# Hybrid conv-retention-MoE block: token loads ahead of the weights, idle products on TensorE, the router on the residual

## What was changed

- The two token tiles are the first loads of the queue, each with a semaphore of its own; the meta tokens and the mixer's norm weights follow, then the weights. Biases and tables, which ScalarE issued, are issued by the weights' queue behind the sixth unit.
- TensorE starts with 18 products of the identity matrix with itself, into a bank that nothing reads, and has 10 more behind the token transposes; the parameter transposes come behind those of the first token tile.
- ScalarE copies the first token tile before any weights and has one weight copy (not four) ahead of the other token copies; VectorE's low parts are reordered alike. The first bias split comes later.
- `norm_ffn_w` is multiplied into the router's weights, and the residual itself is transposed for the router, not the weighted residual. The last mixer group has the first rank product inside it; the second token tile's transposes are drawn apart, the gathers are cut in halves, five idle products are put between, and the products that count each expert's tokens move behind the token sum.

The diff, with little of its context:

```diff
-TAP0, LNW, LNB, BCO, GNW = 0, 256, 264, 272, 280
-NPAR = 296
+TAP0, LNW, LNB, BCO, GNW, FNW = 0, 256, 264, 272, 280, 296
+NPAR = 304
...
-        x_in, meta_in, wmb_in = sem("x_in"), sem("meta_in"), sem("wmb_in")
+        x_in, meta_in, wmb_in = [sem(f"x_in{t}") for t in range(TT)], sem("meta_in"), sem("wmb_in")
         eid_in, par_in, bias_in, tab_in, rout_in, nwb_in = (sem(n) for n in ("eid_in", "par_in", "bias_in", "tab_in", "rout_in", "nwb_in"))
...
             xr = a["x"][0].rearrange("(t p) n -> p t n", p=P)
+            for t in range(TT):
+                sp.dma_start(hx[:, t, :], xr[:, t, :]).then_inc(x_in[t], 16)
             sp.dma_start(hm[0:META, :], a["meta_tokens"]).then_inc(meta_in, 16)
-            sp.dma_start(hx[:, 0, :], xr[:, 0, :]).then_inc(x_in, 16)
             sp.dma_start(wmb, a["norm_mix_w"][0:1, :].to_broadcast([P, D])).then_inc(wmb_in, 16)
-            sp.dma_start(hx[:, 1, :], xr[:, 1, :]).then_inc(x_in, 16)
             for i in range(UC):
...
                 load(2 * i + 1, w_in, U_A + i)
+                if i == 2:
+                    for q in range(3):
+                        sp.dma_start(brows[q * NE:(q + 1) * NE, 0:2 * D], a["b_gate_up"][0]).then_inc(bias_in, 16)
+                        sp.dma_start(brows[q * NE:(q + 1) * NE, 2 * D:3 * D], a["b_down"][0]).then_inc(bias_in, 16)
+                    sp.dma_start(decay[:, :, :], a["decay"]).then_inc(tab_in, 16)
+                    sp.dma_start(cos, a["cos"]).then_inc(tab_in, 16)
+                    sp.dma_start(sin, a["sin"]).then_inc(tab_in, 16)
+                    sp.dma_start(eid[:, :], a["eid"]).then_inc(eid_in, 16)
             for h in range(HEADS):
...
+            def keep_busy(n, bank):
+
+                for _ in range(n):
+                    pe.matmul(pb[:, bank, 0:P], ident[:, :], ident[:, :], start=True, stop=True, skip_group_check=True)
+
             pe.wait_ge(masked, 2)
-            pe.wait_ge(par_in, 16 * 7)
-            for r, n in enumerate((P, P, NPAR - 2 * P)):
-                copyT(pb[:, 0, r * P:r * P + n], prow[0:n, r, :], n).then_inc(cols, 1)
+            keep_busy(18, 2)
             for t in (0, 1, 2):
...
                 ins.then_inc(cols, 1)
+                if t == 0:
+                    pe.wait_ge(par_in, 16 * 8)
+                    for r, n in enumerate((P, P, NPAR - 2 * P)):
+                        copyT(pb[:, 0, r * P:r * P + n], prow[0:n, r, :], n).then_inc(cols, 1)
+            keep_busy(10, 2)
             pe.wait_ge(nlo_done, 3)
...
-                pe.wait_ge(hw_done, 2 * t + half + 1)
+                pe.wait_ge(h2_done, 2 * t + half + 1)
                 for k in range(4 * half, 4 * half + 4):
-                    ins = copyT(pb[:, 4 + 2 * t + half, (k % 4) * P:(k % 4 + 1) * P], hw[:, t, k * P:(k + 1) * P], P)
+                    ins = copyT(pb[:, 4 + 2 * t + half, (k % 4) * P:(k % 4 + 1) * P], hx[:, t, k * P:(k + 1) * P], P)
                 ins.then_inc(x2t, 1)
...
                 for k in range(4 * half, 4 * half + 4):
-                    ins = pe.matmul(pb[:, 4, t * NE:(t + 1) * NE], xn2T[:, k, t * P:(t + 1) * P], wr[:, k, :],
+                    ins = pe.matmul(pb[:, 4 + 2 * t, 0:NE], xn2T[:, k, t * P:(t + 1) * P], wr[:, k, :],
                                     start=(k == 0), stop=(k == KC - 1))
...
-            def gather_first(t, bank):
+            def gather_first(t, bank, half):
...
                 pe.wait_ge(hot_rdy, t + 1)
-                for k in range(KC):
+                for k in range(4 * half, 4 * half + 4):
                     ins = pe.matmul(pb[:, bank, k * SLOTS:(k + 1) * SLOTS], hw[:, t, k * P:(k + 1) * P], hot1[:, t, :],
...
                             pe.wait_ge(merged, KC if k else KC - 2)
+                        if t and n == 3 and k == KC - 2:
+                            pe.wait_ge(route, 1)
+                            pe.matmul(pb[:, 0, 0:NE], before[:, :], mask[:, 0, :], start=True, stop=True,
+                                      skip_group_check=True).then_inc(rank_done, 1)
                         ins = pe.matmul(pb[:, 2 * t + n // 2, n % 2 * UNIT:(n % 2 + 1) * UNIT], yret[:, k, t * P:(t + 1) * P],
...
                     if t and n == 2:
-                        pe.wait_ge(rout_in, 32)
+                        turn_h2(1, 0)
+                        pe.wait_ge(wr_rdy, 1)
                         router(0, 0)
...
-            pe.wait_ge(route, 1)
-            pe.wait_ge(h2_done, 2)
-            pe.matmul(pb[:, 0, 0:NE], before[:, :], mask[:, 0, :], start=True, stop=True).then_inc(rank_done, 1)
-            for half in range(2):
-                turn_h2(1, half)
-            pe.wait_ge(lgt_read, 1)
-            for half in range(2):
-                router(1, half)
-            gather_first(0, 5).then_inc(first_done, 1)
+            router(1, 0)
+            turn_h2(1, 1)
+            gather_first(0, 5, 0)
+            router(1, 1)
+            gather_first(0, 5, 1).then_inc(first_done, 1)
             pe.matmul(pb[:, 1, 0:NE], ones[:, :], mask[:, 0, :], start=True, stop=False)
+            keep_busy(3, 2)
             pe.wait_ge(route, 2)
             pe.matmul(pb[:, 1, 0:NE], before[:, :], mask[:, 1, :], start=False, stop=True).then_inc(rank_done, 1)
-            gather_first(1, 7).then_inc(gathered, 1)
-            pe.matmul(pb[:, 0, NE:2 * NE], ones[:, :], mask[:, 0, :], start=True, stop=False)
-            pe.matmul(pb[:, 0, NE:2 * NE], ones[:, :], mask[:, 1, :], start=False, stop=True).then_inc(rank_done, 1)
+            keep_busy(2, 2)
+            gather_first(1, 3, 0).then_inc(first_done, 1)
+            gather_first(1, 7, 1).then_inc(gathered, 1)
...
-            def hidden(s, at, n0, n=None):
+            def hidden(s, at, n0, n=None, tokens=None):
...
                               start=True, stop=False, skip_group_check=True)
+                if tokens:
+                    pe.wait_ge(xt_rdy, tokens)
                 for i in range(4):
...
-            pe.wait_ge(xt_rdy, 1)
+            pe.matmul(pb[:, 0, NE:2 * NE], ones[:, :], mask[:, 0, :], start=True, stop=False, skip_group_check=True)
+            pe.matmul(pb[:, 0, NE:2 * NE], ones[:, :], mask[:, 1, :], start=False, stop=True,
+                      skip_group_check=True).then_inc(rank_done, 1)
             pe.wait_ge(sel_rdy, 1)
-            hidden(0, lambda n: (n, 1), 0)
+            hidden(0, lambda n: (n, 1), 0, tokens=1)
             pe.wait_ge(table_done, 4)
...
             for name, r0, n in (("conv_dw_b", TAPS * KC, KC), ("conv_ln_w", LNW, KC), ("conv_ln_b", LNB, KC),
-                                ("b_conv_out", BCO, KC), ("ret_gn_w", GNW, 4 * VC)):
+                                ("b_conv_out", BCO, KC), ("ret_gn_w", GNW, 4 * VC),
+                                ("norm_ffn_w", FNW, KC)):
                 sc.dma_start(prow[r0 % P:r0 % P + n, r0 // P, :],
...
                 else:
-                    sc.wait_ge(x_in, 32)
+                    sc.wait_ge(x_in[t], 16)
                 if t:
...
                               accum_out=stat[0:rows_, t:t + 1]).then_inc(sq_done, 1)
-            for q in range(3):
-                sc.dma_start(brows[q * NE:(q + 1) * NE, 0:2 * D], a["b_gate_up"][0]).then_inc(bias_in, 16)
-                sc.dma_start(brows[q * NE:(q + 1) * NE, 2 * D:3 * D], a["b_down"][0]).then_inc(bias_in, 16)
-            sc.dma_start(eid[:, :], a["eid"]).then_inc(eid_in, 16)
-            sc.dma_start(decay[:, :, :], a["decay"]).then_inc(tab_in, 16)
-            sc.dma_start(cos, a["cos"]).then_inc(tab_in, 16)
-            sc.dma_start(sin, a["sin"]).then_inc(tab_in, 16)
-
...
-            for u in range(2):
-                for c in range(2):
-                    high(u, c)
-            sc.wait_ge(cols, 3)
-            sc.activation(par[:, 0:P], pb[:, 0, 0:P], ACT.Copy).then_inc(a_free, 1)
-            sc.activation(par[:, P:NPAR], pb[:, 0, P:NPAR], ACT.Copy).then_inc(a_free, 1)
-            for t in range(3):
-                sc.wait_ge(cols, 4 + t)
+            def tokens_high(t):
                 if t < 2:
...
-            sc.wait_ge(bias_in, 16 * 6)
-            bias_part(slice(0, 3 * NE))
+            sc.wait_ge(cols, 1)
+            tokens_high(0)
+            high(0, 0)
+            sc.wait_ge(cols, 5)
+            tokens_high(1)
+            sc.wait_ge(cols, 6)
+            tokens_high(2)
+            sc.activation(par[:, 0:P], pb[:, 0, 0:P], ACT.Copy).then_inc(a_free, 1)
+            sc.activation(par[:, P:NPAR], pb[:, 0, P:NPAR], ACT.Copy).then_inc(a_free, 1)
+            high(0, 1)
+            high(1, 0)
+            high(1, 1)
...
                 high(u + 3, 1)
+                if i == 0:
+                    sc.wait_ge(bias_in, 16 * 6)
+                    bias_part(slice(0, 3 * NE))
...
                 sc.wait_ge(pow_done, 4 + t)
-                sc.wait_ge(x2t, 2 * t + 2)
+                sc.wait_ge(hw_done, 2 * t + 2)
```

(39 more changed lines are left out.)

## The computation

```python
def rmsnorm(x, w):
    return x * lax.rsqrt(jnp.mean(x * x, axis=-1, keepdims=True) + EPS) * w

h = jnp.concatenate([meta, x], axis=1)
h = h + token_mixer(rmsnorm(h, norm_mix_w), ...)    # h @ w_in (1024 x 10240), conv, retention, w_conv_out, w_ret_out, w_mix_out
xn = rmsnorm(h, norm_ffn_w)

# moe_ffn(xn)
logits = xt @ w_router + b_router
top_v, top_i = lax.top_k(logits, TOP_K)
gates = jax.nn.softmax(top_v, axis=-1)
# for each expert e and its tokens xb:
hgu = xb @ w_gate_up[e] + b_gate_up[e]
h_gate, h_up = jnp.split(hgu, 2, axis=-1)
h_gate = jnp.minimum(h_gate, SWIGLU_LIMIT)
h_up = jnp.clip(h_up, -SWIGLU_LIMIT, SWIGLU_LIMIT)
act = h_gate * jax.nn.sigmoid(SWIGLU_ALPHA * h_gate) * (h_up + 1.0)
y = act @ w_down[e] + b_down[e]                     # summed into the token's row with its gate

out = rmsnorm(h + moe, norm_final_w)[:, N_META:]
```

## Baseline

| | |
|---|---|
| time, median of 3 runs | 1368.54 us (1368.22 to 1371.08) |
| the profiled execution: its time, and its span in the trace | 1370.91 us, 1369.2 us |
| TensorE busy | 1286.0 us (94% of the span) |
| VectorE busy | 540.6 us (39%) |
| ScalarE busy | 262.7 us (19%) |
| moved by DMA | 467.88 MB, mean 342 GB/s over the span |

### Profiler output for the unedited kernel

The page is one execution under the profiler, slowest core; times in us unless marked ns, Lnnn a source line. Parts: engine busy times, 40 slices in busy tenths (PEclk is TensorE's granted clock), DMA queues, the critical chain, the costliest instruction groups (busy, mean ns, idle before and its releaser), DMA issues.

```text
span 1369.2 us, 20966 instructions
## 1 busy us (share of the span) xinstructions
PE 1286.0 (94%) x8359; PEld 721.7 (53%) x8359; DVE 540.6 (39%) x1075; ACT 262.7 (19%) x474; POOL 12.6 (1%) x29
## 2 busy tenths in 40 slices
PE   4999999999999999999999999999899999899996
PEld 4998899898887334333333333333333333333332
DVE  5798898851124423222322222222232222232221
ACT  5554343420103111111110111111011111011111
POOL 1000000000000000000000000000000000000000
PEclk9999999999997999999999999999999999999999
DMA  9653443456563999999999999999999999999995
GB/s 304 214 177 123 153 153 123 154 188 243 191 213 130 370 428 427 428 428 429 428 428 429 428 429 427 429 428 429 429 428 428 428 428 429 428 429 428 428 429 223
DMA packets 89381, 467.88 MB, mean 342 GB/s; under 512 B 5647, under 2 KB 63543, under 8 KB 64679
## 3 DMA queue, kind: packets, MB, share of 16 engines
q1 hardware_dynamic: 88112, 465.27, 83.5%
q10 hardware_dynamic: 1239, 2.20, 0.6%
HBM read 466.41 MB, written 1.05 MB: 341 GB/s over the span
## 4 chain that ended last, share of the span: by engine, by line
PE 65%; DMA 25%; DVE 4%; issue 3%; ACT 2%; ACTq 0%; DVEq 0%; SPq 0%
PE pb L715 21%; PE pb L736 11%; DMA scratch<-in_w_gate_up 10%; DMA split_w<-in_w_gate_up 7%; DMA rT<-in_w_gate_up 7%; PE pb L518 6%; PE pb L520 6%; PE pb L519 6%; PE pb L600 4%; PE pb L649 2%; PE pb L502 2%; ACT ubuf L1008 1%; PE pb L727 1%; DVE ubuf L1390 1%; DVE scratch L1448 1%
## 5 line engine op out<-in xcount | busy, mean ns | idle before, releaser
L1447 DVE TENSOR_SCALAR scratch<-pb 64x512 f32<-64x512 f32 x64 | 43.7, 683 | 460.1 <-PE pb L715 460.1
L518 PE MATMUL pb<-parts,whi 128*128 128x256 f32 (+1 forms) x640 | 185.7, 290 | 5.7 <-DVE parts L1081 5.7
L520 PE MATMUL pb<-parts,wlo 128*128 128x256 f32 (+1 forms) x640 | 183.3, 286 | 0.0
L519 PE MATMUL pb<-parts,whi 128*128 128x256 f32 (+1 forms) x640 | 183.1, 286 | 0.0
L715 PE MATMUL pb<-ring,ubuf 128*64 128x512 f32 x720 | 161.8, 593 | 3.7 <-DMA ring<-in_w_gate_up 3.7
L518 PEld LDWEIGHTS pb<-parts,whi 128*128 128x128 f32 x640 | 121.6, 190 | 8.4 <-issue 8.4
L519 PEld LDWEIGHTS pb<-parts,whi 128*128 128x128 f32 x640 | 121.3, 190 | 1.0 <-issue 1.0
L520 PEld LDWEIGHTS pb<-parts,wlo 128*128 128x128 f32 x640 | 121.6, 190 | 0.0
L715 PE MATMUL pb<-split_w,ubuf 128*64 128x512 f32 x480 | 110.1, 605 | 3.7 <-DMA split_w<-in_w_gate_up 3.7
L736 PE MATMUL pb<-ring,ubuf 128*64 128x512 f32 x448 | 102.3, 598 | 7.2 <-ACT ubuf L1008 4.7
L1068 DVE TENSOR_TENSOR wlo<-ring,whi 128x1024 fp32r<-128x1024 f32 x80 | 97.6, 1222 | 22.0 <-ACT whi L863 22.0
(11 more groups left out here) (225 smaller groups left out, 1345.5 us busy)
## 6 DMA issues: line engine op xcount, KB each, us to landing
ring<-in_w_gate_up SPq DMA_DIRECT2D x45, 2048.0 KB, 28.1
split_w<-in_w_gate_up SPq DMA_DIRECT2D x30, 2048.0 KB, 28.3
ring<-in_w_down SPq DMA_DIRECT2D x28, 2048.0 KB, 24.3
ring<-in_w_in SPq DMA_DIRECT2D x40, 1024.0 KB, 5.1
pair_w<-in_w_gate_up SPq DMA_DIRECT2D x18, 2048.0 KB, 25.5
rT<-in_w_gate_up SPq DMA_DIRECT2D x18, 2048.0 KB, 25.5
scratch<-in_w_gate_up SPq DMA_DIRECT2D x17, 2048.0 KB, 25.4
split_w<-in_w_down SPq DMA_DIRECT2D x14, 2048.0 KB, 31.3
```

The source lines that it names most:

```text
L518: pe.matmul(o, wh, xh, start=first, stop=False)
L519: pe.matmul(o, wh, xl, start=False, stop=False)
L520: ins = pe.matmul(o, wl, xh, start=False, stop=last)
L1447: dve.tensor_scalar(hg, pb[0:SLOTS, 4 + s, :], LIMIT, None, ALU.min).then_inc(min_rdy, 1)
```

## On the chip

Change in run time: -0.46%.

The changed kernel takes 1364.17 us (median of 7 runs, 1362.01 to 1367.38) beside 1371.08 us of the kernel before on the same chip. The ratio is 0.9954, 95% interval 0.9941 to 0.9968: some 6.3 us faster, where 15.5 were forecast, and outside the range that was given. The profiled execution took 1367.38 us, the longest of the seven, with a span of 1365.6 us.

The account below looks back on a forecast made before the run. Where the change acts, a chain of waits, not throughput, was taken to set the pace; from 470 us, full DMA engines. The start's 9.5 us and the routing's 6 sum to 15.5, giving 1353 us, range 1348.5 to 1358.5.

Parts of the forecast that it names:

- 9.5 us from the start: Start: first product 7.5 us earlier, plus 2.1 us because the 4.2 us of half rate would go.
- 6 us from the routing: Routing: one VectorE product saved and full clock put the token sum, the loop and the weight stream about 6 us earlier.
- The first weight product at 17 us, at full clock: Start: earlier tokens and one weight copy ahead instead of four bring it 7.5 us earlier; transposes and idle products hold the clock.
- TensorE is busy throughout, so what the start gains should arrive whole: Between start and routing: no waits of TensorE, so the start's 9.5 us reach the routing whole.
- its worst case: Clock stays low, routing gains nothing, tables between sixth and seventh weight unit starve the projections: 1375 us; 0.02 for slower.
- The token sum about 6 us earlier: Routing: one VectorE product saved; logits, gathers and ranks take about half at full clock; token sum about 6 us earlier.
- The loop starts only about 6 us earlier: Expert loop: first expert falls from 9.32 to 6.88 us, but VectorE's chain ends later, so only about 6 us are gained.
- The weight stream moves with the loop: From 470 us, DMA engines full at 433 GB/s; the stretch begins when first buffers come free, so moves by 6 us.

Follow-up runs that it names:

- The start alone: Kernel before with early token loads, idle products at the start, reordered copies, biases and tables behind the sixth weight unit; routing of before: 1364.38 us, ratio 0.9963.
- The routing alone: Kernel before with residual transposed, norm weights in the router, drawn-apart order and five idle products; start of before: 1368.56 us, ratio 0.9996.

## Looking back

### Why the prediction was wrong

The forecast was 1353 us: 9.5 us from the start, 6 us from the routing, both passed on whole to the weight stream that sets the end. Measured were 1364.17 us beside 1371.08, ratio 0.9954 (0.9941 to 0.9968), some 6.3 us.

**The main cause: the change leaves TensorE two waits, and the forecast counted neither.** Ahead of the loop over the experts TensorE stands for 4.1 us (1.0 and 1.9 us in two traces of before) and then runs at half clock: the loop's first 32 products take 9.52 us, not 6.88. In the projections ScalarE stands for biases that come too late, TensorE then waits 2.7 us, and half clock follows. With an earlier bias load and a filled wait ahead of the loop, the changed kernel took 1356.58 us, ratio 0.9903 (0.9870 to 0.9935): 13.3 us of the 15.5, and the interval lies apart from that of the changed kernel.

Which wait costs more is not settled. By the timed runs of each part alone the start loses 4.4 us of its 9.5 and the routing 5.5 of its 6, with intervals that overlap. In the changed kernel's own trace, of its slowest execution, the start loses more: the last mixer stage is 2.2 us ahead of before.

- **The first weight product at 17 us, at full clock: right.** It ran at 16.74 us, 7.7 us earlier than before. Without the 28 idle products at the start (and with the earlier bias load) it ran at 17.92 us and at half clock, products 0.23 us apart, not 0.12. In the timed runs that difference does not stand out: 0.9951 (0.9935 to 0.9968) and 0.9940 (0.9922 to 0.9958).
- **"TensorE is busy throughout, so what the start gains should arrive whole": this step failed.** It was read from the kernel before, where ScalarE queued the biases itself and stood 0.3 us for them. In the changed kernel they lie behind six weight units and land at 35.55 us. ScalarE, which works in order, stands for 5.4 us; the parts of the fifth weight unit come late; TensorE stands for 2.7 us and runs at half clock until 50 us. The start alone measured 0.9963 (0.9939 to 0.9987), 5.1 us of 9.5. The forecast named the danger in its worst case, but looked at the weight unit behind the tables, not at the biases themselves. With the biases two units earlier ScalarE copied them at 30.07 us, without waiting, and TensorE's wait was gone: SyncE, which issues the queue in order, came to them at 11.8 us, not 18.2. The Trainium skill, "DMA: Bandwidth & Descriptors", section "Queues, rings and completion order", says that each DMA engine takes a queue's descriptors in order. No run here shows that order itself: the larger bias loads took no less time from issue to landing (median 9.8 us, before the edit 8.4), and the gain came from the earlier issue.
- **What the late biases cost.** What that edit alone gives is not settled by the timed runs: 0.9940 (0.9922 to 0.9958) beside 0.9954 (0.9941 to 0.9968). Traces, one execution each, give an estimate. The last mixer stage starts at 389.11, 386.81 and 384.44 us in three kernels with late biases, and at 385.05, 383.42 and 381.75 us in three with earlier ones. The last of each three kept the full clock from the first weight product to there, and they lie 2.7 us apart: that is what late biases cost without the clock. The changed kernel's 389.11 lies 7.4 us behind 381.75: 2.7 us of waiting, some 3.0 for 6.0 us of products at half clock, and 1.7 where the clock fell again at 155 to 165 us with no wait ahead of it.
- **The token sum about 6 us earlier: right.** The first expert's products started 5 to 6 us earlier, counted from the last mixer stage, and at full clock.
- **"The loop starts only about 6 us earlier", and the weight stream with it: this step failed.** The routing alone measured 0.9996 (0.9981 to 1.0010). In its trace the loop's first products started 4.4 to 5.2 us earlier than in two traces of before. The faster TensorE is done with the first expert and the residual well ahead of the last token part, and stands for 4.2 us, 2.0 of them behind that part, with its register loads. Then the loop's first 32 products took 8.58 us and not 6.88, at half clock, so by the second such group 2.7 to 3.5 us of that lead were left. The forecast saw that VectorE's chain ends later than TensorE's own work, but not that TensorE, idle in the meantime, would lose its clock again. With 11 idle products in that wait and the register loads ahead of it, and nothing else changed, the routing measured 0.9953 (0.9939 to 0.9968), 6.4 us: what was forecast, and an interval apart from that of the routing alone. Which share the products have and which the register loads was not tried apart; in the traces the loop starts 1.6 us earlier and its first products take 1.7 us less.
- **The weight stream moves with the loop: right.** With the wait filled, the last wait for weights came 919.7 us behind the mixer stage, not 925.5, as the loop did.

What stays open: whether the bias wait or the wait ahead of the loop costs more, as said. The routing alone had a trace whose last wait for weights came 3 us earlier than before, counted from the mixer stage, while its timed runs show no difference. Executions of one kernel lie up to 7.5 us apart, and not all of that was traced. About 1.1 us of the changed kernel's lead (4.6 us in the loop, 3.5 us at the end) went in the weight stream, for which no run has a reason.

### What to carry to other kernels

When a stage gets faster, look for the next thing its engines wait for in order, above all loads that were moved back in a queue: compare when they land with when the faster engine will ask for them. An engine that is ahead of its partner is not free: here 4 us of idle TensorE ahead of a loop cost its clock as well. Where one trace per kernel is all there is, look for falls of the clock that no edit caused before a difference is put down to the edit: here they were worth up to 3.4 us in a trace. Idle products help only where they end when the awaited data is there: 11, with the register loads moved ahead of the wait, gave the routing its 6 us, while 24 in the changed kernel ran 3 us past the data and gained nothing that could be told.

### What the runs showed of the hardware

- The clock can fall where TensorE does not wait. In the changed kernel with the biases two weight units earlier it was 0.84 and 0.82 of full from 105 to 115 us and 0.66 from 245 to 250 us, at the long products of a retention head, 1.7 us each time; with the filled wait added, the same stretches stayed at full clock. No edit touched them. The changed kernel has one such fall, 0.92 and 0.73 from 155 to 165 us, also worth 1.7 us.
- At the same late low part of the start TensorE waited 1.9, 2.7 and 3.4 us in three traces. Behind the first the clock stayed full; behind the others it was 0.50 and 0.73 from 45 to 50 us.
- Behind the same stand of 4.1 to 4.2 us the same 32 products took 9.52, 8.58, 8.50 and 8.37 us in four traces. The Trainium skill, "TensorE: Matmul & The Clock Gate", section "Part 1: The HAM clock gate", says that the array's clock is held at half until activity releases it, and that the number of slow products differs from run to run; the traces agree, with these four numbers.
- In the kernel without idle products at the start, the granted clock of 15 to 20 us is shown as 1.00, while products are 0.23 us apart, as at half clock elsewhere. Early in a trace the spacing of products says more than that column.
